# Six of the modulation's weight blocks contracted on VectorE instead of TensorE

## What was changed

The last six blocks are contracted on VectorE too, into `late_sums`, two of which lie in `hT` (free once the last gate is computed) and one in `kT`. The sums stand among VectorE's work of branch C and of the output projection. TensorE adds the partitions, two matmuls to a pair of blocks. The fetch order has these blocks earlier, and two of the experts' blocks ahead of the last blocks of the mixers.

```diff
@@ granules
-              "wB", "ada8", "ada9", "gC0", "gC1", "wC", "out0", "out1"]
-    return first + [(l, name) for name in mixers] + [(m, f"ada{n}") for m, n in ada_c(l)]
+              "wB", "ada8", "ada9", "gC0", "gC1", "ada10", "wC", "ada11"]
+    last = [(l, "out0"), (l, "out1")]
+    if l + 1 < DEPTH:
+        ahead = [(l + 1, f"ada{n}") for n in range(4)]
+        last = ahead[0:1] + last[0:1] + ahead[1:3] + last[1:2] + ahead[3:4]
+    return first + [(l, name) for name in mixers] + last
@@ fetch_order
-        at = g.index((l, "out0"))
-        tail = g[at:]
-        early = [(l, 0, "gu0")] + tail[0:6] + [(l, 0, "gu1"), (l, 0, "gu2")] + tail[6:]
-        order += g[:at] + early + [...]
+        at = g.index((l, "gC0"))
+        early = [(l, 0, "gu0"), (l, 0, "gu1"), (l, 0, "gu2")]
+        order += g[:at] + early[0:1] + g[at:-2] + early[1:] + g[-2:]
@@ TensorE
+            def add_partitions(dst, pair, sums):
+                for j in range(2):
+                    row = 2 * pair + j
+                    m = mm(dst[32 * j:32 * j + 32, 0:512], unit_row[:, 31 - row:63 - row], sums[:, j, :], ...)
+                return m
...
-                ada_rows(l, "adaC", batch, 0, min(5, len(batch)))
+                for pair in range(len(batch) // 2):
+                    pe.wait_ge(*ada_read(batch[2 * pair + 1]))
+                    m = add_partitions(dst, pair, late_sums[pair])
+                m.then_inc(full_of(l, "adaC"), 1)
                 dst = claim(l, "places")
...
-                ada_rows(l, "adaC", batch, min(5, len(batch)), len(batch))
@@ ScalarE
+                row_of(l, "adaC", 64)
                 for t in range(TT):
                     act(xtok[:, t, :], ...)
-                row_of(l, "adaC")
@@ VectorE
+            def sum_c(l, row):
+                if row < len(BATCHES[l, "adaC"]):
+                    weighed_sum(BATCHES[l, "adaC"][row], late_sums[row // 2][:, row % 2, :])
...
-                merge("C", 0); merge("C", 1)
+                filled(dv, l, "gC1")
+                sum_c(l, 0)
+                merge("C", 0)
+                sum_c(l, 1)
+                merge("C", 1)
                 filled(dv, l, "rbias")
...
                 for i in range(2):
                     for b in range(2):
+                        sum_c(l, 2 + 2 * i + b)
                         if b == 0:
                             dv.wait_ge(ev("half_out"), 2 * l + i + 1)
                         else:
                             filled(dv, l, f"out{i}")
```

More of the change, by code:

```diff
@@ L91, in fetch_order @@
         g = granules(l)
-        at = g.index((l, "out0"))
-        tail = g[at:]
-        early = [(l, 0, "gu0")] + tail[0:6] + [(l, 0, "gu1"), (l, 0, "gu2")] + tail[6:]
-        order += g[:at] + early + [(l, n, piece) for n in range(NG) for piece in PIECES if (l, n, piece) not in early]
+        at = g.index((l, "gC0"))
+        early = [(l, 0, "gu0"), (l, 0, "gu1"), (l, 0, "gu2")]
+        order += g[:at] + early[0:1] + g[at:-2] + early[1:] + g[-2:]
+        order += [(l, n, piece) for n in range(NG) for piece in PIECES if (l, n, piece) not in early]
     return order
@@ L133 @@
     BATCHES[_l, "adaC"] = [(m, f"ada{n}") for m, n in ada_c(_l)]
-ADA_INNER = [item for (_, name), batch in BATCHES.items() for item in batch[:-1] if name != "adaB"]
+ADA_INNER = BATCHES[0, "adaP"][:-1]
+WEIGHED = [item for l in range(DEPTH) for item in BATCHES[l, "adaB"] + BATCHES[l, "adaC"]]
 GROUPS4 = [(hg, t) for t in range(TT) for hg in range(2)]
@@ L351, in trunk @@
         acc = words(kT, 1024).rearrange("p (i n) -> p i n", i=2)
-        unread = [words(kT, D), words(qT, D)]
+        late_sums = [words(b, 1024, at).rearrange("p (i n) -> p i n", i=2) for b, at in ((hT, 0), (hT, 1024), (kT, 0))]
+        unread = [words(qT, D), words(gate, D, 1024)]
         rt = words(gate, 8 * TT * NE).rearrange("p (i n) -> p i n", i=8)
@@ L387, in ada_read @@
         def ada_read(item):
[L389 to L394, removed]
+            if item in WEIGHED:
+                return ev("weighed_sum"), WEIGHED.index(item) + 1
+            if item == BATCHES[0, "adaP"][-1]:
+                p, n = unit(0, "adaP")
+                return ev(f"psum_full{p}"), n + 1
             return ev("ada_rows"), ADA_INNER.index(item) + 1
@@ L530, in summed_rows @@
             def summed_rows(l, pair):
-                pe.wait_ge(ev("weighed_sum"), len(ADA_B) * l + 2 * pair + 2)
+                pe.wait_ge(*ada_read(BATCHES[l, "adaB"][2 * pair + 1]))
+                add_partitions(bank(l, "adaB"), pair, acc).then_inc(full_of(l, "adaB") if pair == 2 else ev("sum_read"), 1)
+            def add_partitions(dst, pair, sums):
                 for j in range(2):
                     row = 2 * pair + j
-                    m = mm(bank(l, "adaB")[32 * j:32 * j + 32, 0:512], unit_row[:, 31 - row:63 - row], acc[:, j, :], start=pair == 0, stop=True,
+                    m = mm(dst[32 * j:32 * j + 32, 0:512], unit_row[:, 31 - row:63 - row], sums[:, j, :], start=pair == 0, stop=True,
                            skip_group_check=True)
-                m.then_inc(full_of(l, "adaB") if pair == 2 else ev("sum_read"), 1)
+                return m
             def ada_columns(l, name, rows, n, parts=P):
@@ L803, in _ @@
                 m.then_inc(full_of(l, "logits"), 1)
-                claim(l, "adaC")
+                dst = claim(l, "adaC")
                 batch = BATCHES[l, "adaC"]
-                ada_rows(l, "adaC", batch, 0, min(5, len(batch)))
+                for pair in range(len(batch) // 2):
+                    pe.wait_ge(*ada_read(batch[2 * pair + 1]))
+                    m = add_partitions(dst, pair, late_sums[pair])
+                m.then_inc(full_of(l, "adaC"), 1)
                 dst = claim(l, "places")
@@ L827, in _ @@
                 gather(start, 1)
-                ada_columns(l, "colC", "adaC", len(batch))
+                ada_columns(l, "colC", "adaC", len(batch), 64)
                 for p in range(AREAS):
@@ L1148, in set_gain1, with weighed_sum @@
                 V.scalar_tensor_tensor(out=gain1[:], in0=mods(l, 1), scalar=1.0, in1=param("g1", KD * l, KD), op0=ALU.add, op1=ALU.mult).then_inc(ev("gain1_ready"), 1)
[L1150 to L1156, removed]
+            def weighed_sum(item, to):
+                s, fills, _ = WHERE[item]
+                w = slot3(item, KD)
                 dv.wait_ge(ev(f"landed{s}"), 16 * fills)
-                to = acc[:, row % 2, :]
                 link(V.tensor_scalar(to, w[:, 0, :], cond[:, 0:1], None, ALU.mult))
@@ L1164, in weighed_sum, with sum_b @@
                 ins.then_inc(ev("weighed_sum"), 1)
+            def sum_b(l, n):
+                row = ADA_B.index(n)
+                if row and row % 2 == 0:
+                    dv.wait_ge(ev("sum_read"), 2 * l + row // 2)
+                weighed_sum((l, f"ada{n}"), acc[:, row % 2, :])
+            def sum_c(l, row):
+                if row < len(BATCHES[l, "adaC"]):
+                    weighed_sum(BATCHES[l, "adaC"][row], late_sums[row // 2][:, row % 2, :])
             for l in range(DEPTH):
@@ L1296, in _ @@
                 V.tensor_tensor(x2, x2, sin_x1, ALU.add).then_inc(ev("roped"), 1)
-                weighed_sum(l, 4)
-                weighed_sum(l, 5)
+                sum_b(l, 4)
+                sum_b(l, 5)
                 for t, sc in ((0, score0), (1, score1)):
@@ L1328, in _ @@
                     link(V.tensor_scalar(sc, sc, -3.3e38, MASKED, ALU.is_gt, ALU.mult))
-                weighed_sum(l, 6)
+                sum_b(l, 6)
                 def merge(x, i):
@@ L1375, in attention @@
                     for n in later:
-                        weighed_sum(l, n)
+                        sum_b(l, n)
                     filled(dv, l, f"{x}T0"); maxes(2)
```

## The computation

```python
cond = jax.nn.silu(c)                          # 1024 values
for l in range(2):
    mod = cond @ w_ada[l] + b_ada[l]           # w_ada[l]: 1024 x 6144
    shift1, scale1, gate1, shift2, scale2, gate2 = split(mod, 6)
    h = rms_norm(x, g1[l]) * (1 + scale1) + shift1
    ya, yb, yc = mixers(h @ w_in[l])
    merged = gA * (ya @ wA) + gB * (yb @ wB) + gC * (yc @ wC)
    x = x + gate1 * (merged @ w_out[l])
    h = rms_norm(x, g2[l]) * (1 + scale2) + shift2
    x = x + gate2 * experts(h)                 # 32 experts in 8 groups, top 2 of one group
```

## Where the time went without the edit

| what | value |
|---|---|
| time, median of 3 | 1152.78 us (1151.55 to 1153.05) |
| profiled execution: its own time, its span | 1152.95 us, 1151.1 us |
| TensorE matmuls busy | 1026.8 us (89%) |
| VectorE busy, ScalarE busy | 462.6 us (40%), 300.5 us (26%) |
| bytes moved | 332.62 MB, mean 289 GB/s |
| layer 0, TensorE on ada rows (L526) after 350 us | 96 matmuls, 10.7 us |
| layer 1, the same | 32 matmuls |
| layer 0, last update of x to first gather (L819) | 351.06 to 366.95 us |
| layer 1, the same | 911.78 to 927.21 us |
| first gather, 32 matmuls | 3.84 us in layer 0, 5.38 us in layer 1 |
| DMA, 345 to 350 us; 355 to 360 us | 0 GB/s; 397 GB/s |
| longest transfer in the chain of waits of layer 0 | 475.68 us, 43.98 us long |
| granted TensorE clock, mean | 0.972 |

### One profiled run, no edit

The page is one execution under the profiler, slowest core; times in us unless marked ns, Lnnn a source line. Parts: engine busy times, 40 slices in busy tenths (PEclk is TensorE's granted clock), DMA queues, the critical chain, the costliest instruction groups (busy, mean ns, idle before and its releaser), DMA issues.

```text
span 1151.1 us, 14818 instructions
## 1 busy us (share of the span) xinstructions
PE 1026.8 (89%) x6056; PEld 690.8 (60%) x6056; DVE 462.6 (40%) x1070; ACT 300.5 (26%) x560; POOL 2.9 (0%) x10
## 2 busy tenths in 40 slices
PE   4999999999998999779979999999999879976766
PEld 2755658888884454435467556788888645433323
DVE  2134587447314233223331438855452234222223
ACT  2232231252303232212242212323330323211112
POOL 0000000000000000000000000000000000000000
PEclk9899999999999999988999999999999989999988
DMA  9962545655747999999994323657375469999992
GB/s 372 423 249 88 205 162 202 229 212 214 295 149 315 430 409 427 428 427 429 426 427 181 136 84 147 243 203 285 146 293 219 182 250 428 428 426 427 429 428 106
DMA packets 24251, 332.62 MB, mean 289 GB/s; under 512 B 2816, under 2 KB 3072, under 8 KB 4224
## 3 DMA queue, kind: packets, MB, share of 16 engines
q1 hardware_dynamic: 24192, 331.76, 70.4%
HBM read 330.70 MB, written 1.05 MB: 288 GB/s over the span
## 4 chain that ended last, share of the span: by engine, by line
PE 74%; DMA 18%; DVE 3%; ACT 3%; issue 1%; SPq 0%; DVEq 0%
PE pair L554 17%; PE pair L599 13%; DMA ring<-in_w_down 8%; DMA ring<-in_w_gu 8%; PE pair L850 8%; PE pair L689 7%; PE pair L819 5%; PE pair L867 4%; PE pair L876 3%; PE pair L586 3%; PE pair L793 2%; PE pair L762 2%; DMA ring<-in_w_ada 2%; PE pair L608 2%; PE pair L720 1%
## 5 line engine op out<-in xcount | busy, mean ns | idle before, releaser
L554 PE MATMUL pair<-hT,ring 128*128 128x256 f32 x896 | 196.0, 380 | 0.0
L554 PEld LDWEIGHTS pair<-hT,ring 128*128 128x128 f32 x896 | 169.7, 190 | 25.2 <-issue 2.4
L599 PE MATMUL pair<-ring,hT 128*128 128x512 f32 (+1 forms) x384 | 150.9, 549 | 3.1 <-DVE gate L1284 3.1
L599 PEld LDWEIGHTS pair<-ring,hT 128*128 128x128 f32 x384 | 70.4, 190 | 73.3 <-issue 73.2
L850 PE MATMUL pair<-ring,qT 128*32 128x512 f32 x768 | 92.9, 624 | 20.3 <-DMA ring<-in_w_gu 20.3
L819 PEld LDWEIGHTS pair<-gate,hT 128*128 128x128 f32 x640 | 78.8, 201 | 40.5 <-issue 33.7
L819 PE MATMUL pair<-gate,hT 128*128 128x128 f32 x640 | 86.1, 291 | 5.7 <-DVE gate L1480 5.7
L850 PEld LDWEIGHTS pair<-ring,qT 128*32 128x32 f32 x768 | 23.9, 113 | 82.0 <-issue 60.5
L867 PE MATMUL pair<-ring,kT 128*32 128x512 f32 x400 | 49.0, 619 | 23.3 <-DMA ring<-in_w_down 17.9
L876 PE MATMUL pair<-gate,bT 128*128 128x256 f32 x288 | 65.1, 379 | 0.0
L1161 DVE SCALAR_TENSOR_TENSOR kT<-ring,cond,kT 128x512 f32<-128x512 f32 x84 | 63.1, 752 | 3.0
(11 more groups left out here) (285 smaller groups left out, 1218.1 us busy)
## 6 DMA issues: line engine op xcount, KB each, us to landing
ring<-in_w_gu SPq DMA_DIRECT2D x43, 2048.0 KB, 27.5
ring<-in_w_ada SPq DMA_DIRECT2D x24, 2048.0 KB, 8.6
ring<-in_w_down SPq DMA_DIRECT2D x23, 2048.0 KB, 26.1
extra<-in_w_gu SPq DMA_DIRECT2D x21, 2048.0 KB, 21.5
ring<-in_w_in SPq DMA_DIRECT2D x14, 2048.0 KB, 29.2
ring<-in_w_gates SPq DMA_DIRECT2D x12, 2048.0 KB, 7.6
extra<-in_w_down SPq DMA_DIRECT2D x9, 2048.0 KB, 18.9
ring<-in_w_branch SPq DMA_DIRECT2D x6, 2048.0 KB, 7.4
```

Source lines behind the costliest of these rows:

```text
L554: m = mm(dst[:, j * S:(j + 1) * S], w[:, k, j * P:(j + 1) * P], rhs[:, k, :], start=k == 0, stop=k == KD - 1)
L599: m = mm(dst[:, 512 * t:512 * t + n], hT[:, k, t * P:t * P + P], w[:, k, :], start=k == 0, stop=k == KD - 1)
```

## Expected

The prediction took TensorE to bound the output projection and transfers at about 428 GB/s the first layer's experts. It summed 1152.8 + 3.4 − 0.5 + 1.2 + 0.6 = 1157.5 us, range 1153.5 to 1161 us.

## Measured

Slower: a run takes 0.64% more time than it did.

The changed kernel takes 1159.45 us (median of 5, 1158.06 to 1160.34) against 1152.78 us, a ratio of 1.0064 with a 95% interval of 1.0048 to 1.0079: slower by 6.7 us. The 6.7 us are the difference of the two medians. The time lies in the stated range, 2 us above the forecast.

What follows compares the result with a forecast made beforehand.

Steps and rivals of the forecast that it cites:

- The work taken off TensorE is hardly on the path; 0.5 us saved: Behind the router, both layers: little of the narrow matmuls' time is on the path, so about 0.5 us is saved.
- The wait before out1, 3.4 us: Layer 0's output projection: the fourth sum delays out0's second update, so out1's first matmul starts 3.4 us later.
- The earlier transfers can't run ahead: Layer 0's experts: transfers start some 20 us earlier, but no fetch is issued until the second group's last visit.
- The slower clock, 1.2 us: Start of the experts' stage: the gather and the first weights run slower, adding 1.2 us.
- 0.6 us for a late out0 in layer 1 and the restart of the queue: Out0 fetched late behind gu2 in layer 1, plus the queue's restart: 0.6 us added.
- The way to the other side: Layer 0's experts: roughly 19 us of TensorE waits mostly go, giving about 1140 us; faster by over 0.2% had chance 0.13.

## Looking back

### Why the prediction was right in its direction, and what it mis-sized

The change moved six weight blocks of the modulation from TensorE to VectorE, as six sums. The main cause of the 6.7 us lost is the place of one of them, in layer 0: the fourth, 6.0 us of VectorE work, stands between the two updates that add out0, the first half of the output projection, to x. TensorE needs both before it may start out1, the second half. So TensorE waits 3.2 us longer and then runs at a lower clock. With seven of its eight steps left out the kernel took 1151.2 us, against 1151.0 us of the kernel before beside it (ratio 0.9994, 95% interval 0.9981 to 1.0007): no loss is left that the runs could tell from none. That kernel computes one block of layer 1's modulation incompletely; a complete one with the sum at another place wasn't measured.

Point by point:

- **The work taken off TensorE is hardly on the path; 0.5 us saved.** Right. From the last update of x to the gather (the first 32 matmuls of the experts' stage) it is 15.43 us after and 15.89 us before: 0.46 us saved for 10.7 us of matmuls, because VectorE's choice of experts sets that time: after the change TensorE sits idle in it for 4.79 and 3.53 us, both until VectorE is done.
- **The wait before out1, 3.4 us.** Right: out1 starts 18.19 instead of 14.95 us behind out0, 3.24 us more. The other five sums delay nothing that the runs show: with the fourth cut, out1 starts 14.96 us behind out0, as before. VectorE takes its instructions strictly in order (the Trainium skill, "TensorE: Matmul & The Clock Gate", under "Architectural detail: the array is 16× 32×32, not 1× 128×128"); the trace agrees, as the update starts at 338.95 us right behind the sum, though out0's last matmul had ended near 335.7 us.
- **The earlier transfers can't run ahead.** Right. In layer 0 the ten slots for weight blocks were full from about 370 us, and again until the second group's last visit released one, at 425.85 us instead of 416.42 us. With the fetch of the first group's fourth block and all later ones held back until the router's logits, 36 us later, the time was the same (ratio 1.0066, 1.0044 to 1.0088, against 1.0064).
- **The slower clock, 1.2 us.** This step failed, by its size. The first 32 matmuls of out1 took 1.69 us longer, the gather 2.42 us and the experts' first 64 matmuls 1.16 us: 5.3 us in all instead of 1.2 us. The prediction took layer 1's gather (5.4 us) as the measure, which has only the idle time behind the router, and left out the new wait as a second gap. With that gap filled by matmuls of no use, and the wait as long, the kernel took 1153.9 us (ratio 1.0022, 1.0004 to 1.0039, against 1.0064): 4.8 us of the loss are gone by the ratios (2 to 7.5 us by an estimate from the intervals), though the wait stands. In the profile the 32 matmuls took 7.14 instead of 8.83 us. With matmuls of no use behind the router instead, it took 1155.9 us (1.0041, 1.0028 to 1.0054). The two gains overlap: behind either, the same gather and the same 64 matmuls were faster. "TensorE: Matmul & The Clock Gate" of the Trainium skill says, under "What's actually happening", that the throttled state is the default and that activity releases it. The trace agrees: the granted clock was 1.00 while out0 ran, 0.66 at 340 to 345 us, behind the 4.3 us gap, and 1.00 again at 345 to 350 us.
- **0.6 us for a late out0 in layer 1 and the restart of the queue.** Not seen. In layer 1 out0 started without a wait for its weights, and from layer 0's last update of x to the end of the chain the two profiles differ by less than 0.1 us. In layer 0's experts the changed kernel gained what the prediction didn't have: from the end of the experts' first 64 matmuls to the end of the layer it took 200.2 us instead of 202.3 us. Of that, 1.4 us is that the transfer for which TensorE waits longest there, until 519.7 us in the kernel before, came sooner, counted from the end of those 64 matmuls; why isn't settled. It isn't the lead: with the fetches held it came as soon (135.0 us, against 135.1 us changed and 136.6 us before; in all the changed kernels it was 135.0 to 135.2 us). The other 0.7 us lie behind that wait, where the kernel before ran 16 matmuls in 3.64 us that took 1.92 us at the full clock in the changed one, which in turn waited for one more transfer at the end of the layer.

The terms of the two profiled runs: 1.35 us ahead of out0, which kernels equal up to there also show (they differ by up to 4.9 us); +3.24 (wait), +1.69 (out1), −0.46 (gather starts sooner), +2.42 (gather), +1.18 (the experts' first 64 matmuls), −2.09 (rest of layer 0), +0.1 (layer 1), in all 7.4 us, as the spans say. Without the first term it is 6.1 us, against 6.7 us between the medians. That the forecast came within 2 us is in part luck: its clock term was 4.1 us too small, and the 2.1 us gained in the experts' stage and the 0.6 us that it had put for layer 1 and the restart make up for most of that.

The way to the other side was that the early transfers remove what TensorE waits for weights in layer 0's experts, put at 19 us. Those waits were 14.0 us before and 14.1 us after. Nothing of them went. The 19 us also held 5.4 us in which TensorE waited for ScalarE, which no transfer could have removed.

### What to carry to other kernels

Moving work to an engine that is 40% busy is safe only if each piece fits the gap it is put into: a 6.0 us sum in a 3.45 us gap stood before an update that the busiest engine was waiting for. Price a wait of TensorE by itself and the matmuls behind it at the lower clock; here the second was the larger. And before counting on an earlier fetch, look for when the slots come free: transfers that end in a full ring only wait there. A gain of 1 to 3 us in one stage may not reach the whole time: with both the sum cut and the fillers, layer 0 was done 2.7 us sooner than in the kernel before, in the same total time, and it isn't settled where that went.

### What the runs showed of the hardware

- A gap can cost more than its length. Behind the wait of 4.3 us before out1, 32 matmuls took 8.83 us; with 4 us of it filled by matmuls of no use they took 7.14 us, with the wait, VectorE's sums and the transfers as before.
- It may also reach far. With only that gap filled, the gather 31 us later, behind an unchanged gap of 3.5 us, took 5.8 instead of 6.3 us, and the experts' first 64 matmuls 7.0 instead of 9.5 us. This is one profile of each kernel, so that the filling caused it, and not the shift of the schedule by 1.7 us, isn't shown. In different kernels with nearly the same gap (3.52 and 3.53 us) the gather took 5.4, 5.8 and 6.3 us. The Trainium skill ("TensorE: Matmul & The Clock Gate", "What's actually happening") calls the number of slow matmuls variable from run to run of one kernel, by phase; no run here shows that for one kernel, as each was profiled once.
- Matmuls whose results nobody reads made the stage faster: with 24 of them behind the router layer 0 was done 2.4 us sooner (ratio of the whole time 1.0041, 1.0028 to 1.0054, against 1.0064, 1.0048 to 1.0079), with nine before out1 5.2 us sooner (1.0022, 1.0004 to 1.0039).
- With 2.34 us of idle time before the gather, and 0.50 us shortly before that, its 32 matmuls took 5.5 us; behind 1.58 us they took 3.84 us.
